# Latent attention: scores issued two iterations ahead, and a new order on TensorE and VectorE

### What is the reference?

```python
def _attend_dense(q, k, v):
    s = jnp.einsum('bqhd,bkhd->bhqk', q, k, preferred_element_type=jnp.float32) * (QK_DIM ** -0.5)
    pr = jax.nn.softmax(s, axis=-1).astype(v.dtype)
    return jnp.einsum('bhqk,bkhd->bqhd', pr, v)

def _attend_latent(q, k_lat, v_lat, k_ctx, v_ctx):
    k_all = jnp.concatenate([k_lat, k_ctx], axis=1)
    v_all = jnp.concatenate([v_lat, v_ctx], axis=1)
    ...
    o = lax.map(lambda qi: _attend_dense(qi, k_all, v_all), qb)   # blocks of 128 queries
    ...
```

### Which lines change?

TensorE: the scores of iterations 0 and 1 are issued ahead of the loop, and iteration n issues those of n+2 in two places: the first bank after the second group of transpositions (and after `output`), the other two at the end of the iteration, behind the third group of transpositions and the head group. The wait for the low part of the last head group moves from the first to the second group of transpositions. VectorE: in iteration n the copy of the second group, the factor and the division come first, then the row maxima of n+2, then the low part of the head group. The ten iterations of each head pair that hold a head group are 0, 2, 3, 4, 6, 7, 8, 10, 11, 12 in place of 2 to 11. ScalarE's program is the same but for these places.

```diff
--- before.py
+++ after.py
@@ -2429,6 +2429,7 @@
 
                 its = [(2 * c + a, t) for c in range(HEADS // 2) for t in range(NT) for a in range(2)]
                 GR = [(0, 4), (4, 4), (8, 2)]
+                HEAD_AT = (0, 2, 3, 4, 6, 7, 8, 10, 11, 12)
                 N = len(its)
                 CH = [(0, 512), (512, 512), (1024, 256)]
                 s3 = lambda n: ps[:, 3 * (n % 2):3 * (n % 2) + 3, :].rearrange("p a b -> p (a b)")[:, 0:NKEY]
@@ -2458,7 +2459,7 @@
                 def next_head(n):
 
                     c, j = divmod(n, 2 * NT)
-                    return divmod(10 * (c + 1) + j - 2, 5) if 2 <= j < 12 and c + 1 < HEADS // 2 else None
+                    return divmod(10 * (c + 1) + HEAD_AT.index(j), 5) if j in HEAD_AT and c + 1 < HEADS // 2 else None
 
                 @block.tensor
                 def _(pe):
@@ -2471,17 +2472,18 @@
                             tr = pe.transpose(ps[0:QKD, head_bank(h, i), j * P:(j + 1) * P], src[:, t0 + j, h, :], ident[:, :])
                         tr.then_inc(S("ml_htr"), 1)
 
-                    def scores(n):
+                    def scores(n, i):
                         h, t = its[n]
-                        if t == 0:
-                            pe.wait_ge(S("ml_hlo"), 5 * h + 5 if h > 1 else 10)
-                        if n >= 2:
-                            pe.wait_ge(S("ml_e"), n - 1)
-                        for i, (k0, w) in enumerate(CH):
-                            if i == 2 and n >= 4 and n % 2 == 0:
-                                pe.wait_ge(S("ml_o"), n // 2 - 1)
-                            products(pe, ps[:, 3 * (n % 2) + i, 0:w], q_of(h, slice(t * P, (t + 1) * P)),
-                                     k_of(h, slice(k0, k0 + w)), True, True).then_inc(S("ml_s"), 1)
+                        if i == 0:
+                            if t == 0:
+                                pe.wait_ge(S("ml_hlo"), 5 * h + 5 if h > 1 else 10)
+                            if n >= 2:
+                                pe.wait_ge(S("ml_e"), n - 1)
+                        if i == 2 and n >= 4 and n % 2 == 0:
+                            pe.wait_ge(S("ml_o"), n // 2 - 1)
+                        k0, w = CH[i]
+                        products(pe, ps[:, 3 * (n % 2) + i, 0:w], q_of(h, slice(t * P, (t + 1) * P)),
+                                 k_of(h, slice(k0, k0 + w)), True, True).then_inc(S("ml_s"), 1)
 
                     def transposes(n, i):
                         g0, w = GR[i]
@@ -2506,26 +2508,31 @@
 
                     for i in range(10):
                         head(i // 5, i % 5)
-                    scores(0)
+                    for n in range(2):
+                        for i in range(3):
+                            scores(n, i)
                     for n in range(N):
-                        if n + 1 < N:
-                            scores(n + 1)
                         pe.wait_ge(S("ml_e"), n + 1)
                         if n:
                             pe.wait_ge(S("ml_pa"), 2 * n)
                             pe.wait_ge(S("ml_pd"), n)
+                        transposes(n, 0)
                         if n and next_head(n - 1):
                             hh, i = next_head(n - 1)
                             pe.wait_ge(S("ml_hlo"), 5 * hh + i + 1)
-                        transposes(n, 0)
                         transposes(n, 1)
                         if n >= 2 and n % 2 == 0:
                             output(n // 2 - 1)
+                        if n + 2 < N:
+                            scores(n + 2, 0)
                         pe.wait_ge(S("ml_pa"), 2 * n + 1)
                         transposes(n, 2)
                         if next_head(n):
                             pe.wait_ge(S("ml_pd"), n + 1)
                             head(*next_head(n))
+                        if n + 2 < N:
+                            scores(n + 2, 1)
+                            scores(n + 2, 2)
                     output(N // 2 - 1)
 
                 @block.scalar
@@ -2601,9 +2608,8 @@
                     for i in range(10):
                         head(i // 5, i % 5)
                     row_max(0)
+                    row_max(1)
                     for n in range(N):
-                        if n + 1 < N:
-                            row_max(n + 1)
                         dve.wait_ge(S("ml_t"), 3 * n + 2)
                         if n >= 3:
                             dve.wait_ge(S("ml_pv"), (n - 3) // 2 + 1)
@@ -2613,6 +2619,8 @@
                             factor(n // 2)
                         if n >= 2 and n % 2 == 0:
                             output(n // 2 - 1)
+                        if n + 2 < N:
+                            row_max(n + 2)
                         if next_head(n):
                             head(*next_head(n))
                     output(N // 2 - 1)
```

### Where does the old version spend its time?

The page is one execution under the profiler, slowest core; times in us unless marked ns, Lnnn a source line. Parts: engine busy times, 40 slices in busy tenths (PEclk is TensorE's granted clock), DMA queues, the critical chain, the costliest instruction groups (busy, mean ns, idle before and its releaser), DMA issues. The chain is left out here.

```text
span 3250.2 us, 40600 instructions
## 1 busy us (share of the span) xinstructions
PE 2822.3 (87%) x16494; PEld 2301.4 (71%) x16494; DVE 1540.8 (47%) x2184; ACT 1080.6 (33%) x1888; POOL 295.0 (9%) x304
## 2 busy tenths in 40 slices
PE   5999998998998988982987999987899988919997
PEld 3777777776777887881775888746777876817776
DVE  3225544333625314236534121025666653589997
ACT  4213311111215214141235111114555521207776
POOL 0004400000100000000000000003000010101333
PEclk9999999999999998995988899998999999859999
DMA  6554641220301112017423112111000054229998
GB/s 175 187 184 139 197 137 55 68 74 34 117 24 56 52 42 63 14 39 210 130 91 112 27 49 91 49 64 48 1 1 1 3 179 124 110 86 340 368 380 275
DMA packets 272229, 357.43 MB, mean 110 GB/s; under 512 B 54988, under 2 KB 185060, under 8 KB 270381
## 3 DMA queue, kind: packets, MB, share of 16 engines
q1 hardware_dynamic: 228908, 214.15, 20.6%
q0 software_dynamic: 31616, 119.71, 11.4%
q10 hardware_dynamic: 11520, 20.98, 1.8%
HBM read 282.70 MB, written 76.80 MB: 111 GB/s over the span
## 5 line engine op out<-in xcount | busy, mean ns | idle before, releaser
L225 PE MATMUL ps<-h_hi,st_w_lo 128*128 128x512 f32 x592 | 249.0, 421 | 15.9 <-PEq L828 10.1
L222 DVE TENSOR_TENSOR ew_lo<-wraw,ew_hi 128x1024 fp32r<-128x1024 f32 x192 | 247.0, 1338 | 18.3 <-ACT ew_hi L219 17.2
L222 DVE TENSOR_TENSOR w_lo<-wraw,w_hi 128x1024 fp32r<-128x1024 f32 (+2 forms) x116 | 120.0, 1053 | 276.5 <-ACT w_hi L219 275.8
L227 PE MATMUL ps<-h_hi,st_w_hi 128*128 128x512 f32 x592 | 234.3, 396 | 0.0
L226 PE MATMUL ps<-h_lo,st_w_hi 128*128 128x512 f32 x592 | 233.1, 394 | 0.0
L219 ACT ACTIVATE ew_hi<-wraw 128x1024 fp32r<-128x1024 f32 x192 | 197.3, 1060 | 56.3 <-DMA wraw<-w_e_up 44.6
L219 ACT ACTIVATE w_hi<-wraw 128x1024 fp32r<-128x1024 f32 (+2 forms) x116 | 104.0, 917 | 292.7 <-PE ps L227 165.6
L225 PE MATMUL ps<-w_hi,merged_lo 128*128 128x512 f32 (+2 forms) x408 | 161.5, 396 | 37.4 <-DVE w_lo L222 31.2
L225 PE MATMUL ps<-h_hi,w_lo 128*128 128x512 f32 x384 | 156.6, 408 | 19.1 <-DVE w_lo L222 19.1
L225 PE MATMUL ps<-merged_hi,w_lo 128*128 128x512 f32 x400 | 160.5, 401 | 9.8 <-DVE w_lo L222 9.8
L226 PE MATMUL ps<-merged_lo,w_hi 128*128 128x512 f32 x400 | 159.8, 400 | 0.0
(11 more groups left out here) (495 smaller groups left out, 6462.3 us busy)
## 6 DMA issues: line engine op xcount, KB each, us to landing
wraw<-w_in SPq DMA_DIRECT2D x98, 512.0 KB, 4.9
wraw<-w_e_gate SPq DMA_DIRECT2D x64, 512.0 KB, 8.7
wraw<-w_e_up SPq DMA_DIRECT2D x64, 512.0 KB, 7.9
wraw<-w_e_down SPq DMA_DIRECT2D x64, 512.0 KB, 9.9
mod_w<-w_mod POOLq DMA_DIRECT2D x12, 2048.0 KB, 9.5
gates<-st_zo ACTq DMA_DIRECT2D x48, 256.0 KB, 2.0
rw_in<-rw_scan POOLq DMA_DIRECT2D x8, 1280.0 KB, 6.0
mg_gates<-gates POOLq DMA_DIRECT2D x16, 512.0 KB, 4.8
```

The source lines that it names most:

```text
L222: return dve.tensor_tensor(dst, src, hi.bitcast(F32), ALU.subtract)
L225: pe.matmul(out, a[1], b[0], start=first, stop=False)
L227: return pe.matmul(out, a[0], b[0], start=False, stop=last)
```

### How fast was the old version?

| what | value |
|---|---|
| time, median of 3 runs | 3254.71 us (3249.96 to 3255.36) |
| the profiled execution's own time | 3252.33 us |
| its span in the trace | 3250.2 us |
| mean granted TensorE clock | 0.934 |
| PE busy / VectorE busy / ScalarE busy, share of the span | 87% / 47% / 33% |
| the latent attention stage in the trace | about 2279 to 2592 us |
| PE / VectorE / ScalarE busy in 2360 to 2440 us | 73.32 / 52.54 / 44.38 us, granted clock 1.00 |

### What was expected?

The prediction took TensorE to bound the latent attention, about 312 us at full granted clock. A loss of 51 us less a gain of 20 us gave +31 us, 3286 us, range 3270 to 3300 us.

### Faster or slower?

Run time went up by 0.72%.

The changed kernel takes 3270.28 us (median of 5, 3269.48 to 3272.97) against 3249.96 us for the kernel before (median of 5, 3242.18 to 3255.36): ratio 1.0072, 95% interval 1.0054 to 1.0090, so about 0.7% slower (the two medians alone give 1.0063). Forecast: slower, 3286 us in 3270 to 3300.

The account below looks back on a forecast made before the run.

Parts of the forecast that it names:

- The loss: Latent attention: TensorE's second transpositions wait for the low part behind the maxima, about 1.7 us per 30 head groups, 51 us.
- The gain: Latent attention: of 23.4 us TensorE idle before transpositions, about 22 us could go; 20 us counted.
- Iterations without a head group: Latent attention: some 2 us of the 22 left uncounted, the exponential of n+1 ending just as the short odd iteration does.
- A lower clock after the holds: TensorE in the latent attention: a lower granted clock after the stalls would add to the loss; no size given.
- The other side: Latent attention: low part does not hold the transpositions, VectorE having caught up; only the gain left, 3235 us; faster: 0.04.

### Why was the prediction right, and where its size was off?

**Main cause.** The change made the kernel 0.7% slower (ratio 1.0072) because VectorE now takes the row maxima of iteration n+2 before it writes the low part of the head group of iteration n. A head group is one group of transpositions of the next queries or keys into PSUM bank 7, and its low part is what VectorE writes from it. The maxima need the last scores of n, so the low part ends some 2.2 us after the last score matmul starts, and TensorE may not start its next transpositions into bank 7, the second group of the next iteration, until then. In the trace it waits 30 times, once for each head group, 42.9 us in all (1.43 us each). Counted from one start to the next these holds cost 48 us, and what the change saves at TensorE's other waits is 27 us. With that low part alone moved between the maxima, TensorE's order untouched, these waits fell to 4.4 us, the stage from 340.1 to 315.8 us, and the time came back to that of the kernel before (ratio 0.9999, 0.9986 to 1.0012).

**The number itself came out by a narrow margin.** The forecast was +31 us and the kernel lost 20.3. The measured 3270.28 us lies 0.28 us above the lower end of the range; with the kernel before at 3241.15 us, as it was in the experiments, the same ratio would give about 3264 us, outside it. Direction and mechanism were right on their merits; that the time fell inside the range is partly luck.

**The loss, forecast as 1.7 us for each of 30 head groups, 51 us: right in mechanism and nearly in size.** From the last score matmul at s, the forecast had the end of the maxima at s + 1.45, the end of the low part at s + 2.25 and the transpositions due at s + 0.6. In the trace (s = 2321.37) these are s + 1.49, s + 2.15, and a restart at s + 2.21. Four transpositions more take 0.44 us where nothing holds them (eight take 1.04 us, four 0.60), but the second group starts 2.09 us after the first (2321.49 to 2323.58). So counted from start to start this hold delays TensorE by 1.65 us; behind the narrow groups it is 1.39 us: 24 x 1.65 + 6 x 1.39 = 48 us, against the 51 forecast. The maxima themselves were as late as forecast. The forecast's own terms, left unrounded, give the maxima's end at s + 1.41, the low part's at s + 2.16 and a hold of 1.56 us, and it took the six narrower groups for wide ones.

The Trainium skill, in "TensorE: Matmul & The Clock Gate" under "Architectural detail: the array is 16× 32×32, not 1× 128×128", says that ScalarE's and VectorE's queues are strictly first in, first out. By that rule a ready low part cannot pass the maxima in front of it. The trace agrees: its input was ready at 2321.32 and it began at 2322.78, right after the maxima.

**The gain, forecast as 20 us: this term of the sum was the one most mis-sized, and it measured 27 us.** The forecast summed the idle times before the waiting groups, 23.4 us, and set them against a loss counted from start to start. The two measures differ. At one stop of the kernel before the rows read:

```profile
2311.43 0.28 PE L227 MATMUL ps<-merged_hi 96*128 96x256 f32 x1
2311.98 1.06 PE L2489 MATMUL ps<-ident,wraw 128*128 128x128 f32 x8 [0.28 <-DVE merged_lo L2573]
```

The starts are 0.55 us apart; where nothing waits that distance is 0.12 us (2317.64 to 2317.76). The stop costs 0.43 us, but the profile shows 0.28 us of idle time, for the last matmul's record runs on past the time at which the next one could have started. Worked out in this way over the whole stage, the 63 stops before the change cost 34.8 us, where the profile shows 24.7 us of idle time. Of the 44 stops after it the 30 holds cost 48 us and the others 7.4. So the gain was 27 us: 48 - 27 = 21 us, the 20.6 of the stage. Of the 10 us by which the forecast was too high, 7 are the gain and 3 the loss.

**Iterations without a head group, forecast to gain a little: they gained nothing.** These pairs of iterations take 8.92 us against 8.86. The wait for the first ScalarE copy (0.25 us of idle time in a pair) gave way to one of 0.29 us at the end of the short odd iteration, where the next exponential and the ScalarE copy behind it end last. The added entry into a series of scores, left out of the forecast, was about neutral: the matmul after a first score matmul starts 0.32 us behind it, against 0.23 us between the others, but the first one starts 0.03 us after the transposition ahead of it, where transpositions start 0.11 us apart.

**A lower clock after the holds, named as a risk: it did not come.** The granted clock stayed at 1.00 in the stage. How near it was is shown by the kernel before with the low part moved behind the next maxima: its holds of up to 2.0 us brought the mean granted clock of the stage to 0.87, and its stage was 90.9 us longer, about half of it in slower matmuls.

**The other side, 3235 us if the low part did not hold the transpositions: excluded** by the 30 waits. With the hold taken almost away by writing the low part between the maxima, the stage was only 3.7 us shorter than before, since late maxima then make TensorE wait for the exponential (8.8 us, against 1.1). With the low part ahead of all maxima the waits at places other than the low part grew, and the stage was 328.3 us. The new places of the head groups do not make the loss: with the old ones the stage was 3.0 us longer.

### What carries over to other kernels?

When work is moved on an engine that runs in order, list for each consumer what now stands in front of its producer, and when that work's own input arrives; a short operation behind one that needs the end of the other engine's iteration inherits its delay. Place it between the pieces of the longer work, just where its input is ready: ahead of all of them, here, moved most of the wait to other places (24.2 us of waits there). And count gains and losses in one measure, start to start on the bounding engine, since idle time leaves out a part of what each stop costs (0.15 and 0.17 us at the two stops worked out above).

### What did the runs show of the hardware?

TensorE's clock fell with waits that are short beside the work between them. In the changed kernel, holds of 1.5 us at most, once in an iteration or two, left the granted clock at 1.00. In the kernel before with the low part moved behind the next maxima, six holds of up to 2.0 us, 11.2 us in all, stand in a stretch of 54 us; the mean granted clock there was 0.77, and the score matmuls started 0.43 us apart instead of 0.23. In a stretch of 24 us without head groups it was back at 1.00. Over that kernel's stage 46.9 us of added busy time stood beside 58.1 us of holds. Which of the two made the clock fall, the length of a hold or the share of the time that the holds take, no run here separates.

The Trainium skill, in "TensorE: Matmul & The Clock Gate" under "Part 1: The HAM clock gate (the "warmup" mystery)", has two states for a kernel on one core, 1.2 and 2.4 GHz, and no step between them. The two spacings agree with that, and 0.77 is then the mean of a stretch with both.
